# Tile 1's turnings behind fills 8 to 14, and the scaling of x on ScalarE, in an encoder layer on eight cores

## The diff under test

The four blocks of tile 0's x are loaded ahead of the first weight piece. Tile 1's blocks, which were squared, scaled and turned from ahead of the first fill to fill 13, are now squared and scaled at fills 5, 7, 9 and 11 and turned behind fills 8, 10, 12 and 14, their copies one fill later. The weight conversions 2 and 3 move from fills 2 and 5 to fills 3 and 6, the loads of the SSM's matrices from fill 6 to fill 8, and later blocks of x are loaded one block further ahead. In all tiles ScalarE writes the scaled block (a Copy activation with the inverse root as scale) where VectorE did. The waits follow their new writers.

```diff
-    first = [("x", 0, 0), ("x", 0, 1), ("wld", 0), ("consts",), ("x", 0, 2), ("x", 0, 3), ("wld", 1), ...
+    first = [("x", 0, 0), ("x", 0, 1), ("x", 0, 2), ("x", 0, 3), ("wld", 0), ("consts",), ("wld", 1), ...
...
-    first += [("n1", 1, 0), ("n1x", 1, 0), ("wcv", 1)]
+    first += [("wcv", 1)]
...
-        if F == 2:
+        if F == 3:
             first.append(("wcv", 2))
-        if F == 5:
+        if F == 6:
             first.append(("wcv", 3))
-        if F == 6:
+        if F == 8:
             first.append(("natural",))
-        if F % 4 == 1:
+        if F in (5, 7, 9, 11):
+            g = {5: 4, 7: 5, 9: 6, 11: 7}[F]
+            first += [("n1", 1, g % 4), ("n1x", 1, g % 4), ("x", 2, g % 4)]
+        if F % 4 == 1 and F > 12:
             g = (F + 3) // 4 + 4
             if g < 4 * NT:
                 first.append(("n1", g // 4, g % 4))
-        if F % 4 == 3:
+        if F % 4 == 3 and F > 12:
             g = (F + 1) // 4 + 4
             if g < 4 * NT:
                 first.append(("n1x", g // 4, g % 4))
-            if g + 3 < 4 * NT:
-                first.append(("x", (g + 3) // 4, (g + 3) % 4))
-        if F % 4 == 1:
-            g = (F - 1) // 4 + 4
+            if g + 4 < 4 * NT:
+                first.append(("x", (g + 4) // 4, (g + 4) % 4))
+        if F in (8, 10, 12, 14) or F % 4 == 1 and F > 14:
+            g = {8: 4, 10: 5, 12: 6, 14: 7}[F] if F < 16 else (F - 1) // 4 + 4
             if g < 4 * NT:
                 first.append(("fill", "tr0", g // 4, g % 4))
                 trs.append(("th0", g // 4, g % 4))
         elif trs:
-            first.append(trs.pop())
+            first.append(trs.pop(0))
...
+            elif k == "n1x":          # ScalarE
+                t, tb = a
+                g = 4 * t + tb
+                for w in need("act", ("act_rs", "0", t, tb)):
+                    act.wait_ge(*w)
+                act.activation(out=xn1[g % 2], in_=xin[g % 4], func=AF.Copy, scale=rstdN[:, tb:tb + 1]).then_inc(*up("act_xn", t, tb))
...
             if name == "zero":
+                for w in need("dve", ("dve_w", 3), ("act_win", 3)):
+                    dve.wait_ge(*w)
...
-            elif k == "n1x":          # VectorE
-                t, tb = a
-                g = 4 * t + tb
-                for w in need("dve", ("act_rs", "0", t, tb)):
-                    dve.wait_ge(*w)
-                dve.tensor_scalar(out=xn1[g % 2], in0=xin[g % 4], scalar1=rstdN[:, tb:tb + 1], scalar2=None, op0=ALU.mult).then_inc(*up("dve_xn", "0", t, tb))
```

More of the change, by code:

```diff
@@ L401, in make_plan @@
     P = Plan()
-    first = [("x", 0, 0), ("x", 0, 1), ("wld", 0), ("consts",), ("x", 0, 2), ("x", 0, 3), ("wld", 1), ("n1", 0, 0), ("n1x", 0, 0), ("n1", 0, 1), ("n1x", 0, 1), ("nat",)]
+    first = [("x", 0, 0), ("x", 0, 1), ("x", 0, 2), ("x", 0, 3), ("wld", 0), ("consts",), ("wld", 1), ("n1", 0, 0), ("n1x", 0, 0), ("n1", 0, 1), ("n1x", 0, 1), ("nat",)]
     for tb in range(4):
@@ L1134, in fill @@
                 t, tb = a
-                for w in need("pe", ("dve_xn", "0", t, tb), ("dve_c", "ident")):
+                for w in need("pe", ("act_xn", t, tb), ("dve_c", "ident")):
                     pe.wait_ge(*w)
@@ L1509, in act_program @@
                 for w in need("act", ("x%d" % (g % 4), t, tb), ("pe_f", "tr0", (g - 2) // 4, (g - 2) % 4) if g >= 2 else None,
-                              ("dve_xn", "0", (g - 4) // 4, tb) if g >= 4 else None):
+                              ("act_xn", (g - 4) // 4, tb) if g >= 4 else None):
                     act.wait_ge(*w)
@@ L2182, in sp_program @@
                 if g >= 4:
-                    for w in need("sp", ("dve_xn", "0", (g - 4) // 4, (g - 4) % 4)):
+                    for w in need("sp", ("act_xn", (g - 4) // 4, (g - 4) % 4)):
                         sp.wait_ge(*w)
@@ L2243, in sp_program @@
                 t = a[0]
-                for w in need("sp", ("pe_f", "y", t - 6, 1, 1) if t >= 6 else ("pe_f", "ip", NT - 1, 15) if t >= 2 else ("dve_xn", "0", NT - 1, 3), ("st1", t, 3)):
+                for w in need("sp", ("pe_f", "y", t - 6, 1, 1) if t >= 6 else ("pe_f", "ip", NT - 1, 15) if t >= 2 else ("act_xn", NT - 1, 3), ("st1", t, 3)):
                     sp.wait_ge(*w)
```

## The computation

```python
S, D = 4096, 1024           # per core: one sequence; all params as float32
def layer(x, mem, ...):
    h = rms_norm(x, norm_mix_pre)
    q, k, v, u, gates = split(h @ w_in)         # w_in (1024, 4096)
    o_attn = stick_breaking_attention(q, k, v)   # 8 heads x 64, strictly causal
    o_ssm  = s5_branch(u, ...)                   # 32 groups, 64 complex states each
    merged = sig(gates_a) * (o_attn @ w_ba) + sig(gates_s) * (o_ssm @ w_bs)
    x = x + rms_norm(merged @ w_out, norm_mix_post)
    x = x + rms_norm(cross_attention(rms_norm(x), rms_norm(mem)), norm_xa_post)
    x = x + rms_norm(conv_ffn(rms_norm(x)), norm_ffn_post)
    return x
# rms_norm(x, g) = x * rsqrt(mean(x * x) + 1e-6) * g
```

## Where the time went without the edit

| what | value |
|---|---|
| median of 3 runs | 3253.47 us (3247.31 to 3515.98) |
| the profiled execution's own time | 3272.06 us |
| its span, slowest of 8 cores | 3270.5 us |
| spans of the 8 cores | 3233.7 to 3270.5 us |
| PE, ACT, DVE, POOL busy | 91%, 76%, 66%, 13% |

### Profiler output for the unedited kernel

One profiled execution on the slowest core, in us unless ns is written; L12 is line 12 of the kernel. 1 busy time (PEld: TensorE's weight loads), 2 busy tenths in 40 slices (PEclk: granted clock), 3 DMA queues, 4 the chain that ended last, 5 costly groups with the idle time before them and its releaser, 6 DMA issues.

```text
span 3270.5 us, 55507 instructions; the slowest of 8 cores (3233.7 to 3270.5 us)
## 1 busy us (share of the span) xinstructions
PE 2962.1 (91%) x16971; PEld 1339.0 (41%) x16971; DVE 2143.4 (66%) x3873; ACT 2469.3 (76%) x3129; POOL 440.2 (13%) x612
## 2 busy tenths in 40 slices
PE   4988777788999899999999999989999999899989
PEld 2445455434334343433344334333434334333444
DVE  3773089557854786478746884679457955786576
ACT  4445468698789888988888888888898889888552
POOL 1001100001210112011201120011100210111112
PEclk9999989899999999999999999999999999999999
DMA  8887997485945343433354335333443425232643
GB/s 223 156 203 132 177 136 113 137 184 131 142 150 191 94 117 103 159 119 113 97 187 137 102 92 177 129 86 117 161 131 101 129 92 188 76 93 94 192 114 113
DMA packets 463256, 440.48 MB, mean 135 GB/s; under 512 B 54600, under 2 KB 433624, under 8 KB 459864
## 3 DMA queue, kind: packets, MB, share of 16 engines
q1 hardware_dynamic: 411920, 402.17, 41.9%
q0 software_dynamic: 50880, 34.71, 9.5%
q10 hardware_dynamic: 168, 0.04, 0.0%
HBM read 416.95 MB, written 80.74 MB: 152 GB/s over the span
## 4 chain that ended last, share of the span: by engine, by line
PE 68%; ACT 10%; issue 8%; DMA 6%; DVE 5%; SPq 1%; POOL 1%; ACTq 0%; DVEq 0%; POOLq 0%
PE pp L1395 7%; PE pp L1296 6%; PE pp L1398 6%; PE pp L1105 5%; PE pp L1305 5%; PE pp L1380 4%; PE pp L1109 4%; PE pp L1114 4%; PE pp L1348 4%; PE pp L1243 3%; PE pp L1095 3%; PE pp L1251 3%; ACT att_mem L1550 2%; PE pp L1149 2%; ACT att_mem L1558 2%
## 5 line engine op out<-in xcount | busy, mean ns | idle before, releaser
L1558 ACT ACTIVATE att_mem<-pp 128x1024 bf16<-128x1024 f32 (+2 forms) x576 | 548.4, 952 | 196.1 <-PE pp L1398 191.1
L1543 ACT ACTIVATE att_mem<-pp 128x1024 bf16<-128x1024 f32 (+2 forms) x576 | 548.5, 952 | 190.3 <-PE pp L1384 73.6
L1550 ACT ACTIVATE att_mem<-att_mem 128x1024 bf16<-128x1024 bf16 (+2 forms) x576 | 565.7, 982 | 0.4
L1920 DVE TENSOR_TENSOR att_mem<-att_mem 128x1024 bf16<-128x1024 bf16 (+3 forms) x512 | 337.0, 658 | 317.0 <-ACT att_mem L1550 313.4
L1395 PE MATMUL pp<-att_mem,ntri 128*128 128x512 bf16 (+3 forms) x1152 | 331.8, 370 | 48.8 <-ACT att_mem L1550 47.9
L1296 PE MATMUL pp<-work 128*128 128x512 bf16 x1300 | 334.8, 380 | 19.8 <-DVE work L2087 13.8
L1105 PE MATMUL pp<-work 128*128 128x512 bf16 x1300 | 335.0, 380 | 0.0
L2172 POOL TENSOR_TENSOR work<-work 128x512 bf16<-128x512 f32 x176 | 225.6, 1313 | 798.9 <-ACT work L1664 632.5
L1398 PE MATMUL pp<-att_mem,nones 128*128 128x512 bf16 (+2 forms) x1088 | 311.2, 368 | 0.0
L1380 PE MATMUL pp<-att_mem 64*128 64x512 bf16 (+3 forms) x1152 | 216.7, 371 | 67.1 <-ACT att_mem L1558 65.0
L2081 DVE SCALAR_TENSOR_TENSOR work<-pp,cols,work 128x511 f32<-128x511 f32 x352 | 260.3, 740 | 14.2 <-ACT work L1658 13.8
(11 more groups left out here) (272 smaller groups left out, 4924.3 us busy)
## 6 DMA issues: line engine op xcount, KB each, us to landing
work<-up_bf SPq DMA_DIRECT2D x176, 512.0 KB, 5.5
work<-x SPq DMA_DIRECT2D x64, 512.0 KB, 7.0
work<-w_in_bf SPq DMA_DIRECT2D x32, 1024.0 KB, 8.7
work<-down_bf SPq DMA_DIRECT2D x32, 1024.0 KB, 5.5
work<-w_out_bf SPq DMA_DIRECT2D x16, 1024.0 KB, 6.1
work<-xq_bf SPq DMA_DIRECT2D x16, 1024.0 KB, 7.8
work<-xo_bf SPq DMA_DIRECT2D x16, 1024.0 KB, 6.9
out<-work SPq DMA_DIRECT2D x32, 512.0 KB, 3.8
```

Of the source, the lines that this page charges most:

```text
L1543: act.activation(out=ew_sb[n % 4][:, :, c0:TT], in_=pz[:, :, c0:TT], func=AF.Exp).then_inc(*up("act_e", n))
L1550: act.activation(out=sp_sb[n % 2][:, :, c0:TT], in_=ew_sb[n % 4][:, :, c0:TT], func=AF.Ln, bias=1.0).then_inc(*up("act_sp", n))
L1558: act.activation(out=ew_sb[n % 4][:, :, c0:TT], in_=pz[:, :, c0:TT], func=AF.Exp).then_inc(*up("act_w", n))
L1920: dve.tensor_tensor(out=rn[:, :, c1:TT], in0=ro[:, :, c1:TT], in1=s_[:, :, c1:TT], op=ALU.add).then_inc(*up("dve_R", n))
```

## Measured

The kernel needs nearly the same time, 0.29% less.

| | before | changed |
|---|---|---|
| median of 9 runs each | 3250.4 us | 3242.5 us |
| lowest | 3244.2 us | 3235.8 us |
| ratio to before, 95% interval | 1 | 0.9971 [0.9958, 0.9983] |
| the profiled execution's own time | 3272.06 us | 3235.81 us |
| spans of its 8 cores | 3233.7 to 3270.5 us | 3217.2 to 3234.2 us |

By the medians the kernel became 7.9 us (0.3%) faster, by the ratio about 9 us.

What follows compares the result with a forecast made beforehand. The prediction took TensorE to be bound by arrivals in the first 82 us, where the change acts. Tile 1's sooner start (1 us) plus a vanished wait (4 us) took 5 us off 3253, giving 3248 us, range 3234 to 3262.

Steps and rivals of the forecast that it cites:

- the sum of 5 us off: Whole kernel: 1 us from tile 1's sooner start plus 4 us from the turning at 106.36 us, off 3253 us.
- the filled gap mostly comes back as a wait ahead of tile 1: Ahead of tile 1's first fill: the 16 us gap mostly returns as waiting; tile 1 starts near 80.3 us, about 1 sooner.
- the place of the constants' first exponential: On ScalarE: it stands behind tile 1's last scaling, 17 us after 49.1 us, so near 66.4 us instead of 69.18.
- the wait of 4.37 us at tile 2's third block vanishes: Turning at 106.36 us: no more waiting for VectorE's scaling, which stood behind the constants; most of it counted, 4 us.
- the two terms add, 1 + 4: Tile 1's start about 1 us sooner and the vanished wait at 106.36 us worth 4 us, summed to 5 us.
- the rest moves along: Behind the turning at 106.36 us: stores and memory weights set the waits, and everything later shifts with the 5 us.
- The way to the other side: ScalarE, held at tile 1's x, delays the constants 5 us more than counted; scalings add ScalarE time; ends at 3259 us.

## Review

### Why the prediction was right in its time and too small in its gain

**The main cause.** The kernel gained 7.9 us (ratio 0.9971 [0.9958, 0.9983]) because TensorE's fills and the chain of the SSM's constants both get through the first 120 us sooner, which takes the new order and ScalarE's scaling together. TensorE's idle 16 us ahead of the turning of tile 1's first block are filled, so tile 1's last block is turned at 64.7 us instead of 75.8, ahead of the constants' sines; the constants begin at 61.0 us instead of 69.6, and no scaling stands between them on VectorE. Tile 3's first block is then turned at 119.2 us instead of 131.6 (means of four cores), or, counted from the landing of tile 1's x, which scatters by some 2 us, 72.3 us behind it instead of 82.7. With early constants and ScalarE's scaling but the old order and its idle 16 us, that block came 82.5 us behind x, no sooner than before, and the ratio was 1.0001 [0.9984, 1.0018]; with the new order and VectorE's scaling it came 79.0 us behind, with a ratio of 0.9997 [0.9976, 1.0019]; with the old order and ScalarE's scaling 80.1 us behind, with 1.0004 [0.9991, 1.0017]. With the loads put back alone the gain stayed (0.9975 [0.9964, 0.9986]). That the new order alone brings little rests on that block more than on the time, whose interval just reaches the changed kernel's.

**The forecast of 3248 us, with a range of 3234 to 3262, against 3242.5 measured.** The direction held; the sum of 5 us off was too small by 3, and the other 3 us come from the starting point, 3253 us from three executions where nine gave 3250.4. The range of 28 us also holds the kernel before, so a time inside it says little of the mechanism. That 5 came as near to 7.9 as it did is partly luck: at tile 3's first block, where both terms of the sum are in, the change is worth 10 us, twice the forecast, of which 8 to 9 reached the end.

**That the filled gap mostly comes back as a wait ahead of tile 1: right as a wait, wrong in its size.** TensorE does wait 6.60 us there for VectorE's copy behind the constants. But tile 1's first fill starts 6 us sooner (75.15 against 81.37 us on the slowest cores), not 1. The step that failed is the place of the constants' first exponential. It was taken to stand behind tile 1's last square and scaling, 17.3 us after x lands, near 66.4 us; its ScalarE part belongs to the unit that clears the buffers, one fill ahead of them, and ran 13.1 us after x, at 60.73 us. From there to the copy it took 13.1 us where 12.5 were counted. Tile 1's first fill came 5.1 us before its forecast: 4.2 us are this place, 1.5 us are x, which landed at 47.62 us on this core where 49.1 had been taken, and 0.6 us went the other way.

**That the wait of 4.37 us at tile 2's third block vanishes: right, and undersized.** The stretch from tile 2's first turning to tile 3's took 45.6 us before and 38.3 changed, 7.3 us less where 4 were counted. Core 3, TensorE, the kernel before:

```profile
95.16 0.61 PE L1082 MATMUL pp<-ident_bf,work 128*128 128x128 bf16 x8 [1.34 <-ACT work L1529]
...
107.05 1.01 PE L1082 MATMUL pp<-ident_bf,work 128*128 128x128 bf16 x8 [4.37 <-DVE work L1886]
107.85 4.85 PE L1147 MATMUL pp<-work 128*128 128x512 bf16 x16
```

The changed kernel:

```profile
96.21 3.62 PE L1150 MATMUL pp<-work 128*128 128x512 bf16 x16
```

Two things were left out of the sum: a wait of 1.34 us ahead of the second block, which is gone too, and the matmuls behind the 4.37 us wait, whose first 16 took 4.85 us and now take 3.62; from the third block's turning to the fourth's it was 17.9 us and is 16.1. Sixteen fills of 1.73 us, four turnings of 0.45 and 6.6 us of the constants' small matmuls make 36 us, so the stretch is now nearly filled with TensorE's own work.

**That the two terms add, 1 + 4: wrong.** Each part alone takes about 6 us out of that stretch (39.1 us with the order alone, 39.4 with the scaling alone) but turns tile 2's first block 2.4 or 2.6 us later than before, where the two together turn it 5 us sooner. With the order alone, copies and constants queue on VectorE behind scalings that wait for ScalarE (6.27 us for one of them); with the scaling alone, tile 2's first scaling queues on ScalarE behind a sine that waits 3.53 us for VectorE, and TensorE waits 2.17 us for it. In the changed kernel tile 1's scalings are on ScalarE and over before the sines begin; tile 2's first one still stands behind that sine (76.69 us), but TensorE doesn't come to its turning before 80.91 us.

**That the rest moves along: mostly.** Of 12.4 us at tile 3's first block, 11.0 are there at the end of the stage in the profiled executions; without the 2.1 us of x that is 10.3 and 8.9, against 7.9 in the medians. The end of this stage scatters over the eight cores by 27 us before and 18 changed, and the slowest core counts, so what became of the last us or two was not separated. For the same reason the 4 us that each part alone gains at tile 3's first block can't be seen in the time, and the changed kernel with its constants put off by six fills ended its stage at 374.2 us, close to the changed one's 372.4, with a ratio of 0.9994 [0.9975, 1.0013] that doesn't show it. That stays open.

**The way to the other side, ScalarE held at tile 1's x with evictions behind it:** it happened (ScalarE waits 4.99 us for x, to 47.62 us) and cost little, since TensorE went on with fills meanwhile and waited 1.91 us.

On ScalarE's added work: the scaling of 128x1024 took 1.14 to 1.15 us where the square of the same size took 1.05 to 1.06 us. The Trainium skill, ScalarE: Activation LUTs, section What ACT_TABLE_LOAD costs, says that an operand read per partition through a pointer adds about 93 ns; the trace agrees, with 0.09 us, though the two instructions differ in their function too.

### What to carry to other kernels

Where two chains share in-order engines, look up where each unit's part on each engine really stands in the list before timing a chain by it; here one exponential, a fill earlier than assumed, was 4 of the 5 us by which tile 1's start was missed. Two changes that each unblock a different engine need not add: try both together before dropping either, as one alone can only move the queue to the other engine. A wait that appears in place of a filled gap is not yet a loss: putting the constants off took the new 6.6 us wait away and gained nothing (ratio 0.9994). And when single profiled executions are compared, look first at when the data lands: 2 of the 12 us seen inside this stage were that.

### What was not expected of the hardware

The new wait also costs by the clock. Core 3, tile 1's first 16 matmuls, the kernel before and then the changed one:

```profile
82.05 3.61 PE L1149 MATMUL pp<-work 128*128 128x512 bf16 x16 [1.95 <-DVE work L1848]
...
75.88 5.34 PE L1152 MATMUL pp<-work 128*128 128x512 bf16 x16 [6.60 <-DVE work L1859]
```

They took 3.61 us after 1.95 us of idle and 5.34 us after 6.60 us of idle; the granted clock over them and the matmuls just behind (6 us from their start) was 1.00 before and 0.71 changed, so part of that time was at 1.2 and not 2.4 GHz. On all eight cores of the changed kernel they took 5.3 to 6.4 us. Before, they took 3.61 us on six cores, but 5.30 and 5.96 us on the other two after the same 1.96 us of idle (granted clock 0.72 meanwhile), so the longer wait is not all that decides it; what else does stays open. Of the 6.4 us that the first fill is ahead on the four cores (75.4 against 81.8 us), 5.1 are left at tile 2's first turning.

ScalarE's change of function tables, on core 3 of the changed kernel:

```profile
68.86 0.20 ACT L1515 ACTIVATION_READ_ACCUMULATOR work<-work 128x1 f32 x1
69.13 1.28 ACT L1439 ACT_TABLE_LOAD   x1
70.43 0.20 ACT L1439 ACTIVATE lnN<-ssN 128x1 f32<-128x1 f32 x1
```

The load took 1.28 us, and the function behind it began about 1.4 us after the instruction ahead of the load had ended (69.06 to 70.43 us). The Trainium skill, ScalarE: Activation LUTs, section What ACT_TABLE_LOAD costs, gives 1.28 us for the load, as here, and some 1.38 us more for a drain, about 2.66 us in all; here the measurement decides: 1.4 us for this load, and 1.3 to 1.5 us for the 121 loads of this core that began within 0.3 us of the instruction before them.
